# Short full-stationary matmuls between the plain f32 products of layer 1's first eight tiles of a two-layer decoder trunk

## The chip, the cores and the metric

The kernel runs on all 8 cores of one Trainium2 chip, with no exchange between them. The time is the device time of the slowest core in microseconds. TensorE is called PE in the profile (PEld for its weight loads), VectorE is DVE, ScalarE is ACT, SyncE is SP, which issues the DMAs here.

## What is computed

Two layers of a sandwich-normalised mixer, on 512 prompt positions and on 8 sequences of 4 sampled positions. In short:

```python
h = RMSNorm(x) * norm_pre                      # per layer
z = h @ w_in                                   # 2048 -> 5120: q, k, v, gate_A, x_B, gate_B, u, v_C, gate_C
A = sliding-window attention (rotary, sinks) over q, k, v
B = pooling over windows 2/4/8/16 of x_B, then a 128x128 product per group
C = u * (lower-triangular 128x128 mix of LayerNorm(v_C) + bias)
y = concat(A * silu(gate_A), B * silu(gate_B), C * silu(gate_C)) @ w_out
x = x + RMSNorm(y) * norm_post
```

Also returned are the last keys, values and pooling rows of each layer, and the normalised v_C of the sampled positions. All inputs and outputs are f32.

## The kernel before

**Split of the work.** Each core takes 64 prompt positions and one sampled sequence of 4, and computes the 256 positions before its own as well, so that layer 1 needs nothing from other cores. Layer 0 thus has 196 to 324 columns of activations, layer 1 only 68 (its own) to 196 (keys and values). Activations lie with the features on the partitions: `h[:, k, :]` holds features 128k to 128k+127 of all columns.

**Tiles.** Each layer has 56 tiles of 128 output features (`NB`), each with a contraction over 2048 = 16 steps of 128 (`KT`). Tiles 0 to 3 are keys and values (`VS0` is 4), 4 to 7 the v_C features, `Q0` = 8 on the queries and the rest, and tiles 40 to 55 (`OUT0` on) the output projection. The weights of a tile come in two halves of 512 KB each by DMA, issued by SP in `load_half` (line 596) into raw buffers, 5 of them in layer 0 and up to 15 in layer 1; a buffer's DMA waits until its last user is done.

**Three kinds of products.** In layer 0, and in layer 1 from tile 8 on, each weight half is split into a high and a low part in f32r, by ACT (`w_hi`, line 1006) and DVE (`w_lo`, line 1300), and PE makes three f32r products of the parts. In layer 0 the weights are stationary (lines 901 to 906). In layer 1 from tile 8 on the activations are stationary and the weights stream by in 512 columns (`group_half`, lines 880 to 882), with 5 buffers for split halves. The first eight tiles of layer 1 are neither split nor grouped: PE multiplies the raw f32 weights (stationary, 128x128) with the f32 activations `h` in one call, line 898. The profile shows such a plain call as two weight loads and two matmuls of the same columns.

**Order on PE.** It is written out in one program. Layer 1 starts with `keep_warm` (16 plain matmuls of 64 columns into a side bank, line 709). For tiles 0 to 3 the loop runs over the 16 steps k outside and the four tiles b inside, with 196 columns, one PSUM bank `Z[b]` each. For tiles 4 to 7 it runs tile by tile over the 16 steps i, with 132 columns. `side_jobs(n, k)` puts the short jobs (sums, transposes, attention, pooling) between the products by a fixed plan; they write the four banks `B`. In this stretch they write banks 0, 1 and 3. Bank `B[2]` is also the one that `keep_warm` writes.

**Waits around the change.** Each step k of tiles 0 to 3 waits for `h_ready` (ACT, line 1142). The finished step pairs free raw buffers (`kv_used`), the halves of tiles 4 to 7 do so with `half_used`; SP waits on both. ACT and DVE take the finished tiles out of PSUM (lines 1162 and 1343) after `z_ready`.

Of the kernel before, what the change touches and what calls it, by code (L numbers as in the profile page):

```python
# [25 lines left out]
F32R = mybir.dt.float32r  # L26
# [7 lines left out]
KT = D // P  # L34
# [65 lines left out]
SPLIT_AFTER = (0, 1, 3, 5, 7, 9, 11, 13)  # L100

WARM = (12, 5, 16)

ADDS = 2 * KT - 3

# [5 lines left out]
def grouped(l, n):  # L111

    return l == DEPTH - 1 and n >= Q0


def group(n):
    return (n - Q0) // 4
# [100 lines left out]
def dual(l, n):  # L218

    return l == 0 and n >= VS0 and 2 * (NCOL - first_col(l, n)) <= 512  # L220
# [39 lines left out]
def program(nc, xt, w_units, cos_t, sin_t, mask_t, smask_t, inv_t, wmask_t, tri_t, ident_t, g_pre_t, g_post_t, g_row,  # L260
            kc, vc, kc_rows, vc_rows, state_t, sink_t, ssink_t, pool_w, pscale_t, ln_g, ln_b, wt_t, wts_t, bs_t,
            y_out, k_out, v_out, pool_out, vn_out, nk_s, nv_s):
    with ExitStack() as ctx:
        ctx.enter_context(nc.allow_non_contiguous_dma(reason="small parameters and the last columns of a few tiles"))

        def sb(name, shape, dt=F32):
            return ctx.enter_context(nc.sbuf_tensor(name, shape, dt))
# [31 lines left out]
        ident, ones = sb("ident", [P, P]), sb("ones", [P, P])  # L299
# [60 lines left out]
        B = [ctx.enter_context(nc.psum_tensor(f"side{j}", [P, 512], F32)) for j in range(4)]  # L360
# [84 lines left out]
        def evacuated(eng, l, n):  # L445

            if n in (2, 3):
                eng.wait_ge(k_ready, l * 2 + n - 1)
            elif l and n >= GB0:
                eng.wait_ge(silu_ready, parts_done(l, n - GB0))  # L450
            else:
                eng.wait_ge(evac_done, evacuations(l, n))
# [15 lines left out]
        def bank_read(eng, l, n):  # L468

            if n < VS0:  # L470
                eng.wait_ge(kv_raw, l * VS0 + n + 1)
            elif dual(l, n) and n < OUT0:
                eng.wait_ge(z_free, duals(n))
            else:
                evacuated(eng, l, n)
# [220 lines left out]
        def _(pe):  # L696
            pe.wait_ge(set_up, 2)
            for l in range(DEPTH):
# [7 lines left out]
                def keep_warm(count):  # L706

                    for _ in range(count):
                        pe.matmul(B[2][:, 0:CB], ones[:, :], ones[:, 0:CB], start=True, stop=True)  # L709

                def xsum(_):

                    if l == 0:
                        pe.wait_ge(acc_done, KT - 1)
                    else:
                        pe.wait_ge(x_sum_done, KT - 1)
                    return pe.matmul(side.bank("xsum", 0)[:, kv0:NCOL], ones[:, :], acc[:, kv0:NCOL], start=True, stop=True)
# [8 lines left out]
                def ysum(_):  # L726
# [3 lines left out]
                    if l < DEPTH - 1:  # L730
                        keep_warm(WARM[1])
                    pe.wait_ge(sq_ready, (l + 1) * 2 * KT)
# [115 lines left out]
                def side_jobs(n, k):  # L848
                    for key in PLANS[l].get((n, k), ()):
                        side.wait_free(*key)  # L850
                        side.filled(jobs[key[0]](key[1]), *key)

                def landed(n, hf):

                    if (l, n, hf) in SPLITS:
                        low_ready(pe, (l, n, hf))
                    else:
                        slot, use = LANDS[(l, n, hf)]
                        pe.wait_ge(w_landed[slot], 16 * use)

                def group_half(n, hf):

                    c0 = first_col(l, n)
                    slot = WHERE[(l, n, hf)]
                    landed(n, hf)
                    for kk in range(2):
                        k = 4 * (n % 4) + 2 * hf + kk
                        for j in range(2 * k, 2 * k + 2):
                            side_jobs(n, 2 * (j - 8 * (n % 4)))
                            side_jobs(n, 2 * (j - 8 * (n % 4)) + 1)  # L870
                        if n < OUT0:
                            hi, lo = (h2[:, k, part, c0 - NCOL + NF[1] + XB_LEAD:] for part in range(2))
                        else:
                            hi, lo = (mixed(l, k, part) for part in range(2))
                        if OUT0 <= n < OUT0 + 4:

                            pe.wait_ge(mix_ready, parts_done(l, k))
                        o = group_bank(n)[0:NCOL - c0, :]
                        w_h, w_l = (v[slot][:, kk * 4:(kk + 1) * 4, :] for v in (w_hi, w_lo))
                        pe.matmul(o, hi, w_h, start=(k == 0), stop=False)  # L880
                        pe.matmul(o, hi, w_l, start=False, stop=False)  # L881
                        mm = pe.matmul(o, lo, w_h, start=False, stop=(k == KT - 1))  # L882
                    mm.then_inc(half_used if (l, n, hf) in HALVES else group_done, 1)
# [11 lines left out]
                def product(out, n, i, j, hf, rhs, two=False):  # L895

                    if l:
                        return pe.matmul(out, w[LANDS[(l, n, hf)][0]][:, j, :], rhs(None), start=(i == 0), stop=(i == KT - 1))  # L898
                    hi, lo = (v[WHERE[(l, n, hf)]][:, j, :] for v in (w_hi, w_lo))
                    if two:  # L900
                        pe.matmul(out, hi, rhs(None), start=(i == 0), stop=False)  # L901
                        out = out[:, 0:out.shape[1] // 2]
                    else:
                        pe.matmul(out, hi, rhs(0), start=(i == 0), stop=False)  # L904
                        pe.matmul(out, hi, rhs(1), start=False, stop=False)  # L905
                    return pe.matmul(out, lo, rhs(0), start=False, stop=(i == KT - 1))  # L906

                def columns(k, c0):

                    def rhs(part):  # L910
                        if l:
                            return h[:, k, c0 - WIN:NCOL - WIN]
                        return hs[:, k, :, c0:NCOL] if part is None else hs[:, k, part, c0:NCOL]
                    return rhs
# [10 lines left out]
                if l:  # L925
                    bank_read(pe, l - 1, NB - 1)
                keep_warm(WARM[2 * l])
                for k in range(KT):
                    (n, hf), kk = divmod(k // 2, 2), k % 2
                    if l == 0 and k < 2:  # L930
                        if k == 0:
                            pe.wait_ge(lo_first, 1)
                        else:
                            landed(n, hf)
                    elif kk == 0:
                        landed(n, hf)
                    side_jobs(KV0, k)
                    pe.wait_ge(h_ready, l * KT + k + 1)
                    for b in range(VS0):
                        mm = product(Z[b][:, 0:NCOL - kv0], n, k, kk * 4 + b, hf, columns(k, kv0))  # L940
                        if k == KT - 1:
                            mm.then_inc(z_ready, 1)
                    if kk == 1 and k < KT - 1:
                        mm.then_inc(kv_used, 1)

                for n in range(VS0, NB):
                    side_jobs(n, -1)
                    if grouped(l, n):
                        q = group(n)
                        if n == Q0:  # L950
                            pe.wait_ge(h2_ready, KT // 4)
                        if n % 4 == 0 and q < 2:

                            evacuated(pe, l, VS0 + q)
                        elif n % 4 == 0 and n < OUT0 + 8:

                            pe.wait_ge(zt_ready, q - 1)
                        elif n % 4 == 0:

                            evacuated(pe, l, GA0 + 3 if n < OUT0 + 12 else OUT0 - 1)  # L960
                        group_half(n, 0)
                        if n % 4 == 0 and 0 < q <= group(OUT0):
                            group_turn(q - 1)
                        group_half(n, 1)
                        continue
                    bank_read(pe, l, n - NZ)
                    c0 = first_col(l, n)
                    two = dual(l, n)
                    for i in range(KT):
                        if i % HK == 0:  # L970
                            landed(n, i // HK)
                        side_jobs(n, i)
                        if n == OUT0:

                            pe.wait_ge(mix_ready, i + 1)

                        mm = product(Z[n % NZ][:, 0:(NCOL - c0) * (2 if two else 1)], n, i, i % HK, i // HK,
                                     columns(i, c0) if n < OUT0 else mixers(i), two)
                        if i == HK - 1:
                            mm.then_inc(half_used, 1)  # L980
                    mm.then_inc(z_ready, 1)
                side_jobs(NB - 1, KT)

# [841 lines left out]
```

## Time and profile before

| | us |
|---|---|
| timed runs, median of 2 | 561.51 (556.89 and 566.13) |
| profiled execution, its own time | 555.61 |
| its span (slowest core, core 0) | 553.8 |
| spans of the 8 cores | 544.1 to 553.8 |
| PE busy / PE weight loads busy | 523.9 / 446.4 |
| DVE busy / ACT busy | 415.4 / 370.8 |

The profiled execution's own time is 1.8 us above the span of its slowest core. PE is busy for 95% of the span. An average over the span mixes stages with different limits, so the stage of the change is to be read by itself. Matmuls overlap in the records (a start is followed by the next start before its own end), so what one costs is the distance between starts and not its duration.

### The profile page before, as it was taken

What the parts mean: (1) busy time and instruction counts of PE and PEld (TensorE: products, weight loads), DVE (VectorE), ACT (ScalarE), POOL (GpSimd) and SP (SyncE); (2) the same over time, 40 slices, a digit from 0 to 9 for tenths busy, and PEclk for the clock granted to TensorE, in tenths of its full rate; (3) what the DMA queues carried; (4) which work ended last, traced back from release to release, by engine and by line L of the source; (5) the groups of instructions that cost most, each with busy time, mean ns of one, the idle gap of its engine ahead of it and who ended that gap; (6) DMA issues with size and microseconds to landing.
All of it is one profiled execution on the core that took longest, in us unless ns stands there. A gap on an engine that the chain in (4) does not pass through costs nothing.

```text
span 553.8 us, 9170 instructions; the slowest of 8 cores (544.1 to 553.8 us)
## 1 busy us (share of the span) xinstructions
PE 523.9 (95%) x3290; PEld 446.4 (81%) x3290; DVE 415.4 (75%) x783; ACT 370.8 (67%) x686; POOL 0.5 (0%) x8
## 2 busy tenths in 40 slices
PE   6999999999989999999999999999988889998994
PEld 6999999978878899999999999997654456665552
DVE  2888576878997857778666667656898987697875
ACT  4777586776866675566755545467667787687962
POOL 0000000000000000000000000000000000000000
PEclk9999999989998999999999999999999899999998
DMA  8977789995455569899899849899999998999992
GB/s 214 317 187 220 215 194 222 231 255 157 131 151 150 153 129 255 214 234 251 200 238 220 233 107 249 237 260 298 275 319 307 320 334 251 287 236 309 319 265 61
DMA packets 46740, 127.48 MB, mean 230 GB/s; under 512 B 8392, under 2 KB 16088, under 8 KB 46624
## 3 DMA queue, kind: packets, MB, share of 16 engines
q1 hardware_dynamic: 46464, 126.72, 83.0%
q8 instruction: 26, 0.43, 0.3%
q10 hardware_dynamic: 232, 0.18, 0.2%
q14 instruction: 18, 0.15, 0.1%
HBM read 125.63 MB, written 1.77 MB: 230 GB/s over the span
## 4 chain that ended last, share of the span: by engine, by line
PE 63%; DMA 14%; DVE 12%; ACT 6%; issue 4%; DVEq 0%; SPq 0%; ACTq 0%
PE z L901 21%; PE z L906 13%; DMA w<-in_w_units 7%; DMA x<-in_w_units 7%; PE z L898 5%; DVE w_lo L1300 5%; PE z L880 4%; PE z L882 4%; PE z L881 4%; PE z L904 3%; PE z L905 3%; ACT w_hi L1006 3%; PE side L704 1%; PE side L709 1%; DVE prob L1453 1%
## 5 line engine op out<-in xcount | busy, mean ns | idle before, releaser
L1300 DVE TENSOR_TENSOR w_lo<-w,w_hi 128x1024 fp32r<-128x1024 f32 (+1 forms) x151 | 183.3, 1219 | 62.1 <-ACT w_hi L1006 59.7
L906 PE MATMUL z<-hs,w_lo 128*128 128x196 f32 (+3 forms) x768 | 202.3, 263 | 0.0
L901 PE MATMUL z<-hs,w_hi 128*128 128x392 f32 (+1 forms) x640 | 198.6, 374 | 1.7 <-DVE w_lo L1300 1.6
L1006 ACT ACTIVATE w_hi<-w 128x1024 fp32r<-128x1024 f32 (+1 forms) x151 | 158.2, 1051 | 53.9 <-PE z L906 27.8
L906 PEld LDWEIGHTS z<-hs,w_lo 128*128 128x128 f32 x768 | 148.6, 194 | 0.0
L901 PEld LDWEIGHTS z<-hs,w_hi 128*128 128x128 f32 x640 | 121.4, 190 | 8.1 <-issue 7.1
L880 PE MATMUL z<-w_hi,h 128*68 128x512 f32 (+1 forms) x128 | 53.2, 416 | 3.7 <-DVE w_lo L1300 3.7
L881 PE MATMUL z<-w_lo,h 128*68 128x512 f32 (+1 forms) x128 | 51.3, 401 | 0.0
L882 PE MATMUL z<-w_hi,h 128*68 128x512 f32 (+1 forms) x128 | 51.2, 400 | 0.0
L1300 DVE TENSOR_TENSOR w_lo<-x,w_hi 128x1024 fp32r<-128x1024 f32 x33 | 39.3, 1220 | 6.5 <-ACT w_hi L1006 6.2
L904 PE MATMUL z<-hs,w_hi 128*128 128x324 f32 (+1 forms) x128 | 39.6, 309 | 3.6 <-DVE w_lo L1298 3.6
L1006 ACT ACTIVATE w_hi<-x 128x1024 fp32r<-128x1024 f32 x33 | 34.1, 1053 | 8.5 <-DMA x<-in_w_units 5.0
L905 PE MATMUL z<-hs,w_hi 128*128 128x324 f32 (+1 forms) x128 | 39.1, 305 | 0.0
L901 PE MATMUL z<-mix_late,w_hi 128*128 128x392 f32 x128 | 38.2, 362 | 0.0
L1016 ACT ACTIVATE zl<-z 128x196 f32<-128x196 f32 (+1 forms) x48 | 15.8, 329 | 33.2 <-PE z L906 33.2
L906 PE MATMUL z<-mix_late,w_lo 128*128 128x196 f32 x128 | 32.3, 252 | 0.0
L880 PEld LDWEIGHTS z<-w_hi,h 128*68 128x68 f32 (+1 forms) x128 | 18.3, 143 | 15.9 <-issue 6.2
L904 PEld LDWEIGHTS z<-hs,w_hi 128*128 128x128 f32 x128 | 25.2, 197 | 3.9 <-DVE w_lo L1298 3.8
L882 PEld LDWEIGHTS z<-w_hi,h 128*68 128x68 f32 (+1 forms) x128 | 18.3, 143 | 12.2 <-issue 1.0
L880 PE MATMUL z<-w_hi,mix 128*68 128x512 f32 x64 | 25.3, 395 | 2.1 <-DVE mix L1306 1.5
L881 PEld LDWEIGHTS z<-w_lo,h 128*68 128x68 f32 (+1 forms) x128 | 18.4, 144 | 9.0 <-issue 0.6
L882 PE MATMUL z<-w_hi,mix 128*68 128x512 f32 x64 | 25.2, 394 | 0.0
(203 smaller groups left out, 761.7 us busy)
## 6 DMA issues: line engine op xcount, KB each, us to landing
w<-in_w_units SPq DMA_DIRECT2D x160, 512.0 KB, 7.0
x<-in_w_units SPq DMA_DIRECT2D x36, 512.0 KB, 13.7
mix<-in_w_units SPq DMA_DIRECT2D x18, 512.0 KB, 11.7
vn<-in_w_units SPq DMA_DIRECT2D x9, 512.0 KB, 11.4
x<-in_xt SPq DMA_DIRECT2D x7, 324.0 KB, 10.4
w<-in_w_units SPq DMA_DIRECT2D x2, 256.0 KB, 7.8
poolw<-in_pool_w SPq DMA_DIRECT2D x2, 256.0 KB
lnp<-in_ln_g SPq DMA_DIRECT2D x2, 256.0 KB
```

The costliest lines, as they stand in the source:

```text
L704: return pe.transpose(out, src, ident[0:src.shape[0], 0:src.shape[0]])
L880: pe.matmul(o, hi, w_h, start=(k == 0), stop=False)
L881: pe.matmul(o, hi, w_l, start=False, stop=False)
L882: mm = pe.matmul(o, lo, w_h, start=False, stop=(k == KT - 1))
L898: return pe.matmul(out, w[LANDS[(l, n, hf)][0]][:, j, :], rhs(None), start=(i == 0), stop=(i == KT - 1))
L901: pe.matmul(out, hi, rhs(None), start=(i == 0), stop=False)
L904: pe.matmul(out, hi, rhs(0), start=(i == 0), stop=False)
L905: pe.matmul(out, hi, rhs(1), start=False, stop=False)
L906: return pe.matmul(out, lo, rhs(0), start=False, stop=(i == KT - 1))
L1006: act.activation(w_hi[WHERE[(l, n, hf)]][:, c:HK, :], w[slot][:, c:HK, :], ACT.Copy).then_inc(w_hi_ready, 1)
L1016: act.activation(zl[:, n % 2, 0:c], Z[n % NZ][:, c:2 * c], ACT.Copy).then_inc(lo_ready, 1)
L1300: dve.tensor_tensor(w_lo[WHERE[at]][:, c:HK, :], w[LANDS[at][0]][:, c:HK, :], w_hi[WHERE[at]][:, c:HK, :].bitcast(F32), ALU.subtract).then ...
```

## The change

A new helper `pause(i)` issues one matmul of a full 128x128 stationary (the table `ones`, taken as f32r) on 16 columns, into the first 16 columns of side bank `B[2]`, and only in layer 1 and for odd i. In tiles 0 to 3 it is called with the tile's number b after each product, and so acts after b = 1 and b = 3 of each of the 16 steps. In tiles 4 to 7 it is called with the step i after each product but the last, and so acts after i = 1, 3, ... 13. Nobody reads what it writes, and no semaphore hangs on it. Line numbers of the changed kernel from there on are higher by 2 to 9.

```diff
+PAUSE = 16
...
+                def pause(i):
+
+                    if l and i % 2:
+                        pe.matmul(B[2][:, 0:PAUSE], ones[:, :].bitcast(F32R), ones[:, 0:PAUSE].bitcast(F32R), start=True, stop=True)
+
...
                         mm = product(Z[b][:, 0:NCOL - kv0], n, k, kk * 4 + b, hf, columns(k, kv0))
                         if k == KT - 1:
                             mm.then_inc(z_ready, 1)
+                        pause(b)
                     if kk == 1 and k < KT - 1:
                         mm.then_inc(kv_used, 1)
...
                         if i == HK - 1:
                             mm.then_inc(half_used, 1)
+                        if i < KT - 1:
+                            pause(i)
                     mm.then_inc(z_ready, 1)
```

On PE, around a group of transposes in the first of tiles 4 to 7 (`vz` are the finished values, `h,w` a plain product), there stands before:

```order
L898 MATMUL z<-h,vn 128x196 x8
L898 MATMUL z<-h,w 128x132 x17
L704 MATMUL side<-ident,vz 128x128 x4
L704 MATMUL side<-ident,vz 64x128 x2
L704 MATMUL side<-ident,vz 4x128 x2
L898 MATMUL z<-h,w 128x132 x15
```

and now:

```order
L716 MATMUL side<-ones 128x16
L905 MATMUL z<-h,w 128x132 x3
L706 MATMUL side<-ident,vz 128x128 x4
L706 MATMUL side<-ident,vz 64x128 x2
L706 MATMUL side<-ident,vz 4x128 x2
L905 MATMUL z<-h,w 128x132
L716 MATMUL side<-ones 128x16
L905 MATMUL z<-h,w 128x132 x2
```

Nothing has changed places. After each second product of a tile stands the short matmul, and where one tile's last products meet the next tile's first there are three or more products between two of them. No other engine's instructions differ.

## Rows read from the trace of the kernel before

**Rows 1.** The page: busy time of each engine.
```profile
PE 523.9 (95%) x3290; PEld 446.4 (81%) x3290; DVE 415.4 (75%) x783; ACT 370.8 (67%) x686; POOL 0.5 (0%) x8
```

**Rows 2.** Engines by stretch, core 0: us, busy and instructions, PE clock, DMA share.
```profile
339.80:377.20 37.40, 37.37 (x270) 37.21 (x271) 25.67 (x74) 23.36 (x62) 0.00 (x0) 1.00 0.91 251
...
400.00:420.00 20.00, 16.29 (x74) 9.78 (x73) 19.24 (x39) 13.81 (x16) 0.00 (x0) 1.00 0.99 299
420.00:440.00 20.00, 16.55 (x79) 9.48 (x77) 18.17 (x46) 14.62 (x25) 0.00 (x0) 0.91 1.00 330
```

**Rows 3.** Line 898 on core 0: its matmuls, and what PE waited for there.
```profile
L898 PE MATMUL z<-h,w x160: 276/304/404, 339.8 to 375.4; 128*128 128x196 f32 x80, 128*128 128x132 f32 x80
L898 PE MATMUL z<-h,x x48: 276/329/329, 353.2 to 377.2; 128*128 128x196 f32 x32, 128*128 128x132 f32 x16
...
  issue: 0.2, 1
```

**Rows 4.** SP's longest waits, 339 to 378 us, core 0.
```profile
SPq L596 <- PE z L898: 24.4, 14, 2.6
```

**Rows 5.** The chain of waits, core 0: start, us, what.
```profile
336.26 3.52 PE side L709 x32
339.83 16.16 PE z L898 x96
...
366.33 3.39 PE z L898 x30
```

**Rows 6.** PE in order of time around a pooling product in layer 0 (start, us).
```profile
173.82 0.25 PE L906 MATMUL z<-hs,w_lo 128*128 128x196 f32 x1
173.91 0.36 PE L901 MATMUL z<-hs,w_hi 128*128 128x392 f32 x1
174.11 0.25 PE L906 MATMUL z<-hs,w_lo 128*128 128x196 f32 x1
174.20 0.52 PE L821 MATMUL side<-mix,poolw 128*128 128x196 f32 x2
...
174.73 0.25 PE L906 MATMUL z<-hs,w_lo 128*128 128x196 f32 x1
```

**Rows 7.** The weight loads at the same place.
```profile
174.11 0.30 PEld L821 LDWEIGHTS side<-mix,poolw 128*128 128x128 f32 x2
174.39 0.19 PEld L901 LDWEIGHTS z<-hs,w_hi 128*128 128x128 f32 x1
```

**Rows 8.** PE around side jobs of other stationary shapes, and line 842's own row.
```profile
167.20 0.25 PE L906 MATMUL z<-hs,w_lo 128*128 128x196 f32 x1
167.38 0.29 PE L813 MATMUL side<-pst,cv 128*64 128x16 f32 x2
...
201.85 0.38 PE L842 MATMUL side<-wts,vn 4*128 4x4 f32 x2
202.16 0.45 PE L901 MATMUL z<-hs,w_hi 128*128 128x392 f32 x1
202.44 0.25 PE L906 MATMUL z<-hs,w_lo 128*128 128x196 f32 x1
...
L842 PE MATMUL side<-wts,vn x16: 247/258/268, 201.8 to 477.3; 4*128 4x4 f32 x16
```

**Rows 9.** Line 880's matmuls on cores 0, 6 and 5, in this order.
```profile
L880 PE MATMUL z<-w_hi,h x128: 387/394/694, 377.2 to 497.8; 128*68 128x512 f32 x112, 128*84 128x512 f32 x16
L880 PE MATMUL z<-w_hi,h x128: 387/393/701, 378.1 to 496.3; 128*68 128x512 f32 x112, 128*84 128x512 f32 x16
L880 PE MATMUL z<-w_hi,h x128: 387/392/660, 371.1 to 489.2; 128*68 128x512 f32 x112, 128*84 128x512 f32 x16
```

**Rows 10.** Spans and mean granted clock of cores 0 and 6.
```profile
core 0: 553.8 us, clock 0.983
...
core 6: 551.4 us, clock 0.983
```

**Rows 11.** ACT's longest waits for DMA in one group, after 377 us, core 0.
```profile
ACT w_hi L1006 <- DMA mix<-in_w_units: 6.8, 5, 2.6
```

## The prediction

> **What bounds the kernel now.** I read the totals first, then the engines by stretch, then the line that the change touches, and last the chain of waits. The totals say that PE is busy for 523.9 us of 553.8 [rows 1], which alone doesn't say that it is the limit of this stretch. The stretch does: from 339.8 to 377.2 us, between the first and the last plain product of layer 1, PE is busy for 37.37 of 37.40 us at a granted clock of 1.00, the 2.4 GHz level, while DVE has 25.67, ACT 23.36 and the DMA engines a share of 0.91 [rows 2]. Line 898 has 256 records there, two for each of 128 products, 64 of 196 and 64 of 132 columns; the one idle time that PE had before any of them is 0.2 us [rows 3]. Others wait for PE: SP 24.4 us in 14 waits for a raw buffer [rows 4]. So nothing in this stretch can hide time that is added to PE. The chain of waits runs through it on PE too, in pieces of 96 and 30 records of line 898 [rows 5].
>
> After it the picture is mixed: from 400 to 440 us DVE is busy for 19.24 and 18.17 of 20 us, the DMA share is 0.99 and 1.00, and PE is idle for 3.7 and 3.5 us [rows 2]. Whether a delay at 377 us reaches the end is decided there.
>
> **How many are added.** Tiles 0 to 3: 16 steps with two short matmuls each, 32. Tiles 4 to 7: seven each, 28. Together 60, each with one load of 128 stationary columns and 16 moving columns. They have no wait and no reader, and their bank isn't used by another job of the stretch, so only PE's own time counts.
>
> **What one costs.** The trace has no f32r matmul of 16 columns on a full stationary. Four rows bound it.
>
> First, the columns. A pass of a plain product of 196 columns takes 16.16 / 96 = 0.168 us, one of 132 columns 3.39 / 30 = 0.113 us [rows 5]; an f32r matmul of 196 columns is followed by the next start after 0.09 us (173.82 to 173.91, and 174.11 to 174.20) [rows 6]. By that 16 columns are at most 0.09 x 16 / 196 = 0.007 us, next to nothing.
>
> Second, the load. The warm-up matmuls ahead of layer 1 have 64 columns; by the pace of the plain passes of 196 they would follow each other after some 0.055 us. They do so after 3.52 / 32 = 0.110 us [rows 5]. Hence a stationary load of 128 columns takes 0.11 us, runs beside the matmul ahead of it, and one load at most is ahead. In a plain pass of 0.168 or 0.113 us it is hidden, just so in the second case. Around the short matmul this changes: its own load hides behind the last pass of the product before it; the load of the next product can begin only when the short matmul takes its stationary over, and has nothing but 0.007 us to hide behind. So each short matmul puts 0.11 us between two products.
>
> Third, the change of kind, from plain f32 to f32r and back. In layer 0 a plain pooling product of 196 columns stands between f32r products. From one low product to the next it is 0.29 us without it (173.82 to 174.11) and 0.62 us with it (174.11 to 174.73) [rows 6]. The difference, 0.33 us, is the two passes' own columns, 2 x 0.168. Their loads begin at 174.11 and the f32r load after them at 174.39 [rows 7], in the running of the matmul ahead. Crossing over therefore costs nothing beyond the 0.11 us, for a stationary of the same 128x128 shape, as here.
>
> Fourth, against it: at side jobs with other shapes the loads are not ahead. The step from line 906 to line 813 is 0.18 us (167.20 to 167.38) where 0.09 is usual. Behind line 842, whose second matmul begins about 201.97 (the pair's 0.38 us less the 0.26 of one), the next begins at 202.16, 0.19 us later, and the one after it 0.28 us on, where 0.20 is usual (173.91 to 174.11) [rows 6, 8]. All three on each short matmul would be 0.09 + 0.19 + 0.08 = 0.36 us. Those jobs change the rows or the columns of the stationary; the short matmul doesn't.
>
> I take 0.11 us, the row of the same shape, with 0.007 and 0.36 as the ends. The stretch grows by 60 x 0.11 = **6.6 us**, to 44.0 us. 32 x 0.11 = 3.5 us of that fall on tiles 0 to 3.
>
> The Trainium skill, page "TensorE: Matmul & The Clock Gate", section "Wait — 56ns, not 53.3ns?", says that starts of matmuls never come closer than about 25 ns however few the columns are; an estimate by that page alone, with loads left out, would be 60 x 0.025 = 1.5 us. The warm-up row at 0.110 us speaks against it as a price.
>
> **What becomes of 6.6 us.** From the first to the last grouped product on layer-1 activations (line 880) it is 118.2 us on core 6 (378.1 to 496.3) and 118.1 us on core 5 (371.1 to 489.2), though they begin it 7 us apart; core 0 takes 120.6 us (377.2 to 497.8) [rows 9]. From there to the end it is 55.1 us on core 6 and 56.0 us on core 0 [rows 9, 10]. A core that comes later thus ends later by the same amount, with all its idle time of PE inside: those waits are for DVE and ACT, whose work follows PE's, and shift with it. Core 0 has 2.4 + 0.9 = 3.3 us more than core 6, and there ACT waits for DMA, 6.8 us in the longest group alone [rows 11]. These transfers start when PE frees buffers, so they shift as well, but the stretch now takes 44.0 us for the same bytes, and its DMA share falls from 0.91 to about 0.91 x 37.4 / 44.0 = 0.77; transfers then land sooner after their issue, and some of the 3.3 us may be won back.
>
> So core 6 comes to 551.4 + 6.6 = 558.0 us, core 0 to 553.8 + 6.6 = 560.4 us or down to 557.1 us. The slowest core ends between 558.0 and 560.4; I take the middle, 559.2, which is 5.4 us over 553.8. With the 1.8 us around the span that is 561.0 us against the profiled 555.61, or **+1.0%**. The two timed runs before are 556.89 and 566.13 with a median of 561.51; on the lower one the sum is 562.3 us, on the median 566.9. I forecast **562 us**, from the profiled run and the timed run next to it.
>
> **Rivals.** (a) *Both loads hide.* If PE fetched the load after the short one ahead too, only the columns were left, 60 x 0.007 = 0.4 us, and the profiled run would give 556.0 us. Against it stands the pace of 0.110 us of the warm-up. Chance 0.07. The Trainium skill (same page, section "Step-by-step: what each phase is for") lets PE pull loads ahead of running matmuls in a window of 64 instructions, which could be read so; the warm-up row bears out one load ahead and no more.
>
> (b) *The delay is swallowed.* PE's 7.2 us of idle time in 400 to 440 us [rows 2] is as long as the delay. If the DMA stream set the end on the slowest core, and not PE's arrival, the time would stay 555.6 to 557 us. For it speaks the DMA share near 1.00; against it that cores 5 and 6 take the same 118 us from different starts. Chance 0.08.
>
> (c) *PE drains around each short matmul.* The mechanism of line 842 at every place, if it is the kind of product and not the shape that stops the load from going ahead: 60 x 0.36 = 21.6 us, 577.2 us. With the loss on the far side alone, 0.19 + 0.08, it is 16.2 us and 571.8 us. It makes the kernel slower by over 2% from 11.1 / 60 = 0.185 us each. The pooling product speaks against it, but that is a long one in whose columns something may hide. Chance 0.13.
>
> (d) *Faster.* It would take PE running quicker elsewhere. The clock in the stretch is 1.00 already, so nothing is to be had there; in 420 to 440 us it is 0.91 [rows 2], a loss of 1.8 us at most, and even with it back the 6.6 us stand against it. Chance 0.02.
>
> **How the numbers follow.** The forecast has 0.70, the rivals 0.30. The range goes from 556, which takes in (a) and (b), to 573, which takes in the drained far side of (c) and the higher of the timed runs with 5.4 us more. Outside lie the full drain and a faster kernel. About 2% is what a measurement of this kernel can tell from no change: slower by more than that are (c), 0.13, and 0.01 of the forecast; within it is 0.84; faster 0.02.
>
> **What would show it.** On the changed kernel's trace, 60 matmuls of 16 columns in layer 1 on every core; the start of the next product about 0.11 us after each; 44 us from the first to the last plain product with PE still busy throughout; a DMA share near 0.77 there; 118 us again for the first to the last line of the grouped products (line 887 then). If the stretch grows by 6.6 us and the span doesn't, (b) is right. If it grows by 16 us or more, it is (c). A granted clock other than 1.00 in the stretch would upset the whole sum.

## The result, and the profile after

| | before | changed |
|---|---|---|
| median of runs, us | 557.2 (12 runs, from 554.19) | 563.02 (13 runs, from 560.8) |
| ratio to before | | 1.0118, 95% interval 1.0080 to 1.0156 |
| profiled execution, own time / span, us | 555.61 / 553.8 | 563.21 / 561.4 |

The change costs 1.2%, which is 6.6 us on 557.2; the interval goes from 4.5 to 8.7 us. The medians of all runs lie 5.8 us apart. The forecast was +1.0% and 562 us. Single executions in which the cores of one die ran at a lower granted clock than those of the other, or that took over 1.5% longer than the fastest of their kernel, are left out of every ratio here.

The cores view of the changed kernel; core 2 is now the slowest, beside it cores 5 and 6 (before [rows 10]):

```profile
core 2: 561.4 us, clock 0.985
...
core 5: 553.5 us, clock 0.989
core 6: 559.6 us, clock 0.980
```

The plain products and the short matmuls (line 898 is now 905, the short ones are line 716), on core 2. Columns: duration ns min/median/max, first and last start in us, forms:

```profile
L905 PE MATMUL z<-h,w x160: 276/329/413, 340.0 to 381.7; 128*128 128x196 f32 x80, 128*128 128x132 f32 x80
L905 PE MATMUL z<-h,x x48: 276/329/413, 355.5 to 383.9; 128*128 128x196 f32 x32, 128*128 128x132 f32 x16
...
L716 PEld LDWEIGHTS side<-ones x60: 190/190/190, 340.5 to 383.4; 128*128 128x128 f32 x60
L716 PE MATMUL side<-ones x60: 257/310/310, 340.6 to 383.4; 128*128 128x16 f32 x60
```

There are 60, and the stretch runs from 340.0 to 383.9 us, 43.9 us against 37.4 [rows 3]. The engines in just this stretch on core 2 (columns: us; busy us and instructions of PE, PEld, DVE, ACT and POOL; PE clock; DMA share; GB/s), first before and then after:

```profile
335.10:372.40 37.30, 37.30 (x269) 37.11 (x270) 25.47 (x74) 24.24 (x63) 0.00 (x0) 1.00 0.84 235
```
```profile
340.00:383.90 43.90, 43.90 (x329) 43.82 (x330) 25.45 (x74) 24.14 (x63) 0.00 (x0) 1.00 0.92 232
```

PE is busy all of it at a clock of 1.00. On this core the DMA share rose, from 0.84 to 0.92, at nearly the same GB/s. On the seven others it was 0.75 to 0.82 after the change, against 0.83 to 0.93 before. Core 0, the slowest core before [rows 2], now shows:

```profile
340.10:384.00 43.90, 43.90 (x329) 43.81 (x330) 25.46 (x74) 24.13 (x63) 0.00 (x0) 1.00 0.77 223
```

The bytes of the stretch aren't the same as before: 251 GB/s over 37.4 us are 9.4 MB on core 0, and 223 GB/s over 43.9 us are 9.8 MB; on core 2 it is 8.8 and 10.2 MB.

Two of the short matmuls in order of time, core 2, PE and then its weight loads:

```profile
345.22 0.31 PE L716 MATMUL side<-ones 128*128 128x16 f32 x1
345.39 0.91 PE L905 MATMUL z<-h,w 128*128 128x196 f32 x4
346.00 0.31 PE L716 MATMUL side<-ones 128*128 128x16 f32 x1
```
```profile
345.19 0.19 PEld L716 LDWEIGHTS side<-ones 128*128 128x128 f32 x1
345.36 0.63 PEld L905 LDWEIGHTS z<-h,w 128*128 128x128 f32 x4
```

From one short matmul to the next it is 0.78 us. The four passes between them take 4 x 0.168 = 0.67 us at the pace of [rows 5], so each short one adds 0.11 us. The load of the short one begins at 345.19, beside the last pass ahead of it. That of the next product begins at 345.36, 0.03 us ahead of that product's own start, so nothing long is left for it to run beside. (Starts are modelled: the short matmul's stands at 345.22, 0.03 us after its load began, though that load takes longer. The distance from one to the next is what can be read.)

What follows the stretch, line 887 on cores 2, 6, 5 and 0, to be read against [rows 9]:

```profile
L887 PE MATMUL z<-w_hi,h x128: 387/395/692, 383.9 to 504.7; 128*68 128x512 f32 x112, 128*84 128x512 f32 x16
```
```profile
L887 PE MATMUL z<-w_hi,h x128: 387/394/695, 382.3 to 504.4; 128*68 128x512 f32 x112, 128*84 128x512 f32 x16
```
```profile
L887 PE MATMUL z<-w_hi,h x128: 387/394/700, 379.5 to 497.7; 128*68 128x512 f32 x112, 128*84 128x512 f32 x16
```
```profile
L887 PE MATMUL z<-w_hi,h x128: 387/394/702, 384.1 to 502.2; 128*68 128x512 f32 x112, 128*84 128x512 f32 x16
```

Core 5 takes 118.2 us as before and core 0 118.1 us, where it had 120.6. Core 2 takes 120.8 us and core 6 122.1 us. The engines over just these grouped products, on cores 5, 2 and 6, tell the two apart:

```profile
379.50:497.70 118.20, 111.01 (x553) 67.94 (x552) 101.31 (x183) 89.66 (x141) 0.00 (x0) 0.97 0.94 295
```
```profile
383.90:504.70 120.80, 110.96 (x553) 67.75 (x552) 101.56 (x183) 89.66 (x141) 0.00 (x0) 0.97 0.97 283
```
```profile
382.30:504.40 122.10, 113.93 (x553) 69.66 (x552) 101.52 (x183) 89.85 (x141) 0.00 (x0) 0.94 0.96 285
```

Core 2 has the busy time of core 5 and 2.6 us more idle time of PE. Core 6 has a clock of 0.94 in place of 0.97 and 2.9 us more busy time, so most of its extra is clock. On the slowest core, core 2, some time is still lost to DMA, as on core 0 before. Its waits, first SP's in the stretch (33.1 us against 24.4 on core 0 before [rows 4]) and then ACT's for DMA behind it (`w_hi`, line 1006 before, is line 1016 now):

```profile
SPq L598 <- PE z L905: 33.1, 15, 3.0
```
```profile
ACT w_hi L1016 <- DMA w<-in_w_units: 7.3, 9, 2.5
...
ACT w_hi L1016 <- DMA x<-in_w_units: 5.0, 10, 1.3
...
ACT w_hi L1016 <- DMA mix<-in_w_units: 3.7, 4, 2.5
```

### The profile page after: what moved, and what is told of

The parts are those of the page before. It is cut to its first block, busy times and chain, and to the rows that moved or that the text cites. A ratio compares the mean times of both kernels' runs of the same rounds, so it can differ in the third digit from the quotient of the medians.

```text
span 561.4 us, 9290 instructions; the slowest of 8 cores (550.7 to 561.4 us)
## 1 busy us (share of the span) xinstructions
PE 530.6 (95%) x3350; PEld 453.4 (81%) x3350; DVE 415.5 (74%) x783; ACT 370.9 (66%) x686; POOL 0.5 (0%) x8
## 4 chain that ended last, share of the span: by engine, by line
PE 65%; DMA 13%; DVE 11%; ACT 6%; issue 3%; SPq 1%; DVEq 0%; ACTq 0%
PE z L908 21%; PE z L913 12%; PE z L905 7%; DMA w<-in_w_units 6%; DVE w_lo L1310 5%; PE z L887 4%; PE z L889 4%; PE z L888 4%; DMA mix<-in_w_units 4%; PE z L911 3%; DMA x<-in_w_units 3%; PE z L912 3%; ACT w_hi L1016 3%; PE side L706 1%; PE side L711 1%
## 5 line engine op out<-in xcount | busy, mean ns | idle before, releaser
L887 PE MATMUL z<-w_hi,mix 128*68 128x512 f32 x64 | 25.3, 395 | 3.0 <-DVE mix L1316 1.5
L905 PE MATMUL z<-h,w 128*128 128x196 f32 (+1 forms) x160 | 27.1, 322 | 0.1
## 6 DMA issues: line engine op xcount, KB each, us to landing
mix<-in_w_units SPq DMA_DIRECT2D x18, 512.0 KB, 10.2
```

## The experiments

All but one, which is the kernel before itself, change the short matmuls or where they stand. In each diff "-" is the changed kernel. They ran in four sets; each set had runs of the kernel before beside it and was on another chip. "Stretch" is the time from the first to the last plain product, as above.

**128 columns in place of 16.**

```diff
-PAUSE = 16
+PAUSE = 128
```

> The 60 short matmuls get 128 moving columns in place of 16; nothing else changes. Theory (the load sets the price: the next product's weight load of 0.11 us starts when the short matmul takes the array over): 128 columns of f32r run in about 0.06 us (0.09 us per 196), still under 0.11, so the stretch from the first to the last plain product stays at 43.9 us and the time at that of the changed kernel (ratio to before 1.01). Rival (the price is issue and columns): eight times the columns, 60 x 0.05 = 3 us more, a stretch of 47 us.

Measured on core 3 of the trace:

```profile
L905 PE MATMUL z<-h,w x160: 276/329/404, 340.2 to 382.0; 128*128 128x196 f32 x80, 128*128 128x132 f32 x80
L905 PE MATMUL z<-h,x x48: 276/329/383, 355.7 to 384.2; 128*128 128x196 f32 x32, 128*128 128x132 f32 x16
```

The stretch is 44.0 us: eight times the columns are free, since they run under the load that is open anyway. The ratio, 0.9883 (0.9827 to 0.9940), is not the 1.01 expected. The kernel before took 566.09 us in this set, 9 us more than in the result above, and the last experiments bear on why; the median here is 560.93 us, 2 us from that of the changed kernel.

**Plain f32 short matmuls.**

```diff
-                        pe.matmul(B[2][:, 0:PAUSE], ones[:, :].bitcast(F32R), ones[:, 0:PAUSE].bitcast(F32R), start=True, stop=True)
+                        pe.matmul(B[2][:, 0:PAUSE], ones[:, :], ones[:, 0:PAUSE], start=True, stop=True)
```

> The 60 short matmuls are plain f32 and not f32r: two loads and two passes of 16 columns each. Theory (load): each load behind a short pass stands open, 2 x 0.11 us each, so the stretch is 37.4 + 60 x 0.22 = 50.6 us, and the kernel about 13 us slower than before (ratio 1.023). Rival (it is the change of kind between f32 and f32r that costs the 0.11 us): with plain ones there is no change of kind, the stretch is at or below 43.9 us.

```profile
L905 PE MATMUL z<-h,w x160: 276/329/413, 341.8 to 389.8; 128*128 128x196 f32 x80, 128*128 128x132 f32 x80
L905 PE MATMUL z<-h,x x48: 276/329/413, 359.5 to 392.5; 128*128 128x196 f32 x32, 128*128 128x132 f32 x16
```

The stretch is 50.7 us on core 4, 13.3 us more than before: two loads each, 0.22 us. The rival of the change of kind is out. The median was 568.2 us; the ratio of 1.0043 (1.0013 to 1.0073), where 1.023 was expected, belongs to the same set as the one above.

**A stationary of 32 columns.**

```diff
-                        pe.matmul(B[2][:, 0:PAUSE], ones[:, :].bitcast(F32R), ones[:, 0:PAUSE].bitcast(F32R), start=True, stop=True)
+                        pe.matmul(B[2][0:32, 0:PAUSE], ones[:, 0:32].bitcast(F32R), ones[:, 0:PAUSE].bitcast(F32R), start=True, stop=True)
```

> The stationary of the short matmuls has 32 columns in place of 128 (output on 32 partitions), f32r, 16 moving columns. Theory (what stands open is the load of the next product, 128 columns whatever the short one has): still 0.11 us each, a stretch of 43.9 us. Rival 1 (the short matmul's own load is the price): a quarter of it, 0.03 us each, a stretch of 39 us. Rival 2 (another stationary width stops loads from going ahead, as around line 813): 0.2 us or more each, a stretch of 49 us or more.

Line 716's loads on core 5, and the plain products' last rows:

```profile
L905 PE MATMUL z<-h,w x160: 276/329/413, 341.3 to 383.0; 128*128 128x196 f32 x80, 128*128 128x132 f32 x80
L905 PE MATMUL z<-h,x x48: 276/329/413, 356.8 to 385.2; 128*128 128x196 f32 x32, 128*128 128x132 f32 x16
...
L716 PEld LDWEIGHTS side<-ones x60: 110/110/110, 341.8 to 384.7; 128*32 128x32 f32 x60
```

The short matmul's own load is recorded with 110 ns in place of 190, and the stretch is 43.9 us all the same. So its own load is hidden, and what is paid is the load behind it. Nor does another number of columns in the stationary keep the loads from going ahead. The median was 559.95 us, the ratio in the same set 0.9872 (0.9842 to 0.9901).

**A stationary of 32 rows.**

```diff
-                        pe.matmul(B[2][:, 0:PAUSE], ones[:, :].bitcast(F32R), ones[:, 0:PAUSE].bitcast(F32R), start=True, stop=True)
+                        pe.matmul(B[2][:, 0:PAUSE], ones[0:32, :].bitcast(F32R), ones[0:32, 0:PAUSE].bitcast(F32R), start=True, stop=True)
```

> The stationary of the short matmuls has 32 rows in place of 128 (32 partitions of both operands), 128 columns. Theory (a stationary of other rows makes PE finish what runs before it loads, as around line 842 in the trace before): up to 0.36 us each, a stretch of 37.4 + 60 x 0.27 to 0.36 = 54 to 59 us and a ratio to before of 1.03 to 1.04. Rival (those gaps came from something else at these side jobs): 0.11 us each as with 128 rows, a stretch of 43.9 us.

PE in order of time on core 3, then its loads:

```profile
345.67 0.27 PE L716 MATMUL side<-ones 32*128 32x16 f32 x1
345.87 0.93 PE L905 MATMUL z<-h,w 128*128 128x196 f32 x4
346.73 0.27 PE L716 MATMUL side<-ones 32*128 32x16 f32 x1
```
```profile
345.67 0.18 PEld L716 LDWEIGHTS side<-ones 32*128 32x128 f32 x1 [0.23 <-issue]
345.87 0.63 PEld L905 LDWEIGHTS z<-h,w 128*128 128x128 f32 x4
```

From one to the next it is 1.06 us, 0.39 us more than the four passes, and by the stretch it is (61.1 - 37.4) / 60 = 0.40 us each. Here the load of the short matmul doesn't begin beside the pass ahead (the loads sit idle for 0.23 us) but with the short matmul itself, and the next load begins 0.20 us later, together with its own product. The stretch was 61.1 us (336.3 to 397.4), above the 54 to 59 expected. The median was 577.95 us and the ratio in the same set 1.0185 (1.0132 to 1.0237), where 1.03 to 1.04 was expected. The full drain of line 842 is real, and it comes with another number of rows, as it did there; my 0.36 us for it was 0.04 low. The Trainium skill, page "TensorE: Matmul & The Clock Gate", section "LDWEIGHTS (loading the stationary operand)", says that a load with 32 rows takes as long as one with 128 rows; the loads' records agree, 181 against 190 ns. So what costs here comes with the change of rows and isn't a longer load.

**After every product.**

```diff
-                    if l and i % 2:
+                    if l:
```

> A short matmul after every plain product (for tiles 4 to 7 all but the last of a tile): 64 + 60 = 124 instead of 60. Theory (each costs a load of 0.11 us, and PE's delay reaches the end): the stretch is 37.4 + 124 x 0.11 = 51.0 us, the spans of cores that don't wait for DMA 13.6 us longer than before, the ratio to before about 1.023. Rival (part of a delay is swallowed behind the stretch): the stretch is the same, and the time grows by clearly less than twice that of the changed kernel.

```profile
L905 PE MATMUL z<-h,w x160: 276/329/413, 336.4 to 384.8; 128*128 128x196 f32 x80, 128*128 128x132 f32 x80
L905 PE MATMUL z<-h,x x48: 276/329/413, 354.1 to 387.5; 128*128 128x196 f32 x32, 128*128 128x132 f32 x16
```

51.1 us on core 5, so 13.7 / 124 = 0.11 us each; ratio 1.0252 (1.0203 to 1.0301), which is 14.0 us on 555.19. I ran it a second time:

> The kernel with 124 short matmuls, a second time. Theory: a stretch of 51.0 us, a ratio of 1.025 as before where the clock of the kernel before holds. In a set where it doesn't, more short matmuls than the changed kernel has keep the clock at 0.98 to 0.99 on more cores, and the ratio is about 1.00; if they don't, cores at 0.93 to 0.94 appear here too.

Ratio 1.0271 (1.0227 to 1.0316), 15.0 us on 555.12, with a stretch of 51.1 us again. All cores of its trace had 0.980 or more, so nothing is told about the clock.

**Only in tiles 0 to 3.**

```diff
-                        if i < KT - 1:
-                            pause(i)
```

> Only the 32 short matmuls of tiles 0 to 3 stand, those of tiles 4 to 7 are out. Theory: 32 x 0.11 = 3.5 us, a stretch of 40.9 us, and a ratio to before of 1.006. Rival (the price lies mostly on the 132-column products, whose passes of 0.113 us are just as long as a load and have nothing to spare): clearly less than half of the changed kernel's 6.5 us.

```profile
L905 PE MATMUL z<-h,w x160: 276/329/413, 336.5 to 375.6; 128*128 128x196 f32 x80, 128*128 128x132 f32 x80
L905 PE MATMUL z<-h,x x48: 276/329/413, 352.0 to 377.4; 128*128 128x196 f32 x32, 128*128 128x132 f32 x16
```

The stretch is 40.9 us (336.5 to 377.4, core 0); ratio 1.0065 (1.0041 to 1.0089), 3.6 us for 32 short matmuls. The 28 in tiles 4 to 7 thus cost the other half. Once more:

> The kernel with the 32 short matmuls of tiles 0 to 3 alone, a second time, beside a fresh set of the kernel before. Theory: a stretch of 40.9 us and a ratio of 1.006 wherever the kernel before holds its clock. In the set where the kernel before was traced with two pairs of cores at 0.81 from the plain products on, the fall began in tiles 0 to 3; if it is these products that draw the clock down there, short matmuls between them alone keep it up through tiles 0 to 3, and in such a set the ratio is 1.00 or below. If the set shows no such cores, nothing is told about it.

Ratio 1.0069 (1.0039 to 1.0099), 3.8 us on 555.12, and a stretch of 41.0 us. This set too held its clock.

**The same 60 elsewhere**, in the output tiles of layer 1 instead of the first eight.

```diff
                         mm = pe.matmul(o, lo, w_h, start=False, stop=(k == KT - 1))
+                        if n >= OUT0 and k < KT - 1:
+                            pause(1)
...
-                        pause(b)
...
-                        if i < KT - 1:
-                            pause(i)
```

> The same number of short matmuls, 60, of the same shape, but none in the first eight tiles: they stand behind the third product of each step in the output tiles of layer 1 (line 882 before), where the stationary has 68 columns and passes have 512. Theory (the price is the load of the next stationary, here 68 columns and so about 0.11 x 68 / 128 = 0.06 us): the 60 cost 3.5 us of PE and the ratio to before is 1.005. Rival 1 (a fixed price of 0.11 us): 6.6 us and a ratio of 1.012. Rival 2 (the end is set by the weight stream there, not by PE): no longer than before, ratio 1.000.

Line 887 in the output tiles, core 5 of this kernel, and then line 880 on core 5 of the kernel before:

```profile
L887 PE MATMUL z<-w_hi,mix x64: 387/426/435, 491.3 to 540.5; 128*68 128x512 f32 x64
```
```profile
L880 PE MATMUL z<-w_hi,mix x64: 387/392/430, 489.9 to 535.4; 128*68 128x512 f32 x64
```

49.2 us against 45.5: 3.7 us for 60, 0.06 us each, which is what 0.11 us for 128 columns gives for a stationary of 68. The ratio is 1.0062 (1.0027 to 1.0097), 3.4 us. The same instruction costs half as much where the stationary behind it is half as wide. And the output tiles are bound by PE as well, though the DMA engines have a share of 0.8 there: the rival of the weight stream, by which the time would have stayed the same, is out.

**Before, changed, and a sparse one, traced in one set.** Because of the odd ratios of the first four experiments I ran three kernels together: the kernel before as an experiment, the changed one, and one with `i % 4 == 3` in place of `i % 2`.

> The kernel before, unchanged, run as an experiment of its own, with a trace. In the first set of experiments the runs of the kernel before took 563 to 570 us with a granted clock of about 0.94 on four or more cores, where the changed ones beside them showed 0.98 to 0.99 and took 560 us. Theory (the clock belongs to that set of runs and not to the kernel): ratio 1.000 to the kernel before, and in the trace a clock of 1.00 in the stretch of the plain products. Rival (the plain products without short matmuls between them draw the clock down): where the clock is 0.94 on a core, the stretch of line 898 shows it below 1.00 and is longer than 37.4 us.

> The changed kernel, unchanged, beside the kernel before. Theory (PE's added loads are all there is): a stretch of 43.9 us, a clock of 1.00 in it, a ratio of 1.012. Rival (the short matmuls keep the clock up where it would fall): where the kernel before has cores at 0.94, this one has none, and the ratio is below 1.00; where it has none, 1.012.

> A short matmul after every fourth product only: 16 in tiles 0 to 3 and 12 in tiles 4 to 7, 28 in all. Theory: 28 x 0.11 = 3.1 us, a stretch of 40.5 us and a ratio of 1.006. Rival of the run before: if fewer short matmuls hold the clock as well, it is faster than the kernel before wherever that has cores at 0.94.

The medians were 566.99, 573.03 and 571.89 us; the shared runs of the kernel before had 578.01, 11 us more than the same kernel in the first of these. So no time of this set can be compared, and no ratio could be formed; only its traces and clocks tell something. Two cores of the trace of the kernel before, then two of the changed one's:

```profile
core 0: 548.0 us, clock 0.990
...
core 3: 563.9 us, clock 0.937
```
```profile
core 0: 550.4 us, clock 0.992
...
core 2: 567.8 us, clock 0.937
```

The kernel before on its core 3, first its plain products, then by stretch (columns as above):

```profile
L898 PE MATMUL z<-h,w x160: 309/322/405, 340.3 to 381.7; 128*128 128x196 f32 x80, 128*128 128x132 f32 x80
L898 PE MATMUL z<-h,x x48: 309/375/375, 354.9 to 383.8; 128*128 128x196 f32 x32, 128*128 128x132 f32 x16
```
```profile
340.00:345.00 5.00, 4.94 (x31) 4.84 (x30) 5.00 (x19) 4.38 (x14) 0.00 (x0) 1.00 1.09 318
345.00:350.00 5.00, 5.00 (x30) 5.00 (x29) 5.00 (x19) 4.14 (x12) 0.00 (x0) 0.91 0.67 230
350.00:355.00 5.00, 5.00 (x27) 5.00 (x26) 2.70 (x10) 2.18 (x7) 0.00 (x0) 0.81 0.54 147
...
480.00:500.00 20.00, 20.00 (x88) 13.10 (x87) 13.35 (x15) 13.27 (x17) 0.00 (x0) 0.81 0.83 260
```

And the changed kernel's core 2, in its plain stretch and after:

```profile
336.90:380.80 43.90, 43.90 (x329) 43.81 (x330) 25.46 (x74) 24.14 (x63) 0.00 (x0) 1.00 0.83 232
410.00:420.00 10.00, 10.00 (x42) 6.46 (x40) 9.70 (x19) 5.77 (x6) 0.00 (x0) 0.83 0.99 279
500.00:520.00 20.00, 18.66 (x75) 11.11 (x74) 16.73 (x17) 14.20 (x16) 0.00 (x0) 0.81 0.99 261
```

In the trace of the kernel before, four cores (2, 3, 6 and 7) fell to a granted clock of 0.81 within the plain products and stayed near it up to the output tiles; on core 3, PE had been busy at 1.00 for all but 0.06 us of the 5 us before. In the changed kernel's trace the plain products ran at 1.00 on all eight cores. Two cores fell later, among the grouped products, and stayed low through the output tiles, so they ended at 567.8 and 566.9 us, later than the four of the kernel before (561.3 to 564.5). With 28 short matmuls, core 2 was at 0.98 in 340 to 345 us and at 0.81 from 345 us on, in the plain products again, and core 3 fell there too.

Over all runs of this set, the 11 of the kernel before had four or six cores with a mean clock below 0.945. The 6 of the changed kernel had none in one run, two in four and four in one; the 6 with 28 short matmuls had two in four runs and six in two. In the first set all 13 runs of the kernel before had at least two such cores, and 12 of them four or more, while 20 of the 22 runs of the four kernels beside it had none below 0.977. The other two had a whole die at 0.85 to 0.90, as one of the 13 had at 0.81 to 0.84. That explains the odd ratios of the first set: it is the kernel before that was slow there.

## Why the prediction was right or wrong

**What bounds the stretch** was right: PE busy for 43.90 of 43.90 us at 1.00.

**The price** was right: 0.11 us each, 6.5 us in the stretch for a sum of 6.6. The experiments on it agree with the load of the *next* stationary, and with none of the rivals tried: more columns cost nothing, a second load doubles it, a narrower stationary of its own changes nothing, and a narrower stationary behind it halves it. One reading on the way was wrong: I put the late loads at lines 813 and 842 down to a change of rows or of columns. A change of rows does it (0.40 us), one of columns doesn't (43.9 us with 32 columns); what made the extra 0.09 us ahead of line 813 stays open.

**Rival (a)**, both loads hidden, is out by the 43.9 us. **Rival (c)**, the drain, is what a stationary of other rows does, 0.40 us; a full stationary of the other kind doesn't cause it.

**What becomes of the 6.6 us** was right in the main: most or all of it reaches the end. The term I took off, 1.2 us as the middle between nothing and 2.4, isn't borne out and isn't refuted either. The ratio gives 6.6 us, with 4.5 to 8.7 as its interval, and the forecast 5.4 lies in it. Where the kernel before held its clock, the time follows the number of short matmuls: 32, 60 and 124 of them give 3.6, 6.6 and 14.0 us, each 0.11 us, and the repeats of 32 and 124 give 3.8 and 15.0. The stretch alone grows by 3.5, 6.5 and 13.7 us, so nothing is seen to come back, but each of these times is uncertain by 1 us or more. **Rival (b)**, the swallowed delay, is out.

On core 0, for which I argued it, things went as I had said they might. Its DMA share fell to 0.77, it lost no time in the grouped products any more (118.1 us for 120.6) and 0.7 us more behind them, ACT waited 7.3 us for DMA in the three groups above in place of 17.4, and its span was 558.9 us, between 557.1 and 560.4. But another core was now the slowest. Core 2 took up the stretch at 340.0 us where it had 335.1 in the trace before, and in the grouped products PE was idle on it for 2.6 us more than on core 5, with 16.0 us of such waits of ACT. The weak step was to take the loss of one core in one trace for a property of the slowest core: which core loses time to DMA, and how late each comes to the stretch, differs from one execution to the next. That the bytes of the stretch stay the same was wrong too, and the share of 0.77 on core 0 is in part luck, as its bytes rose by 4%. Why the transfers are slow on some cores and not on others stays open. That cores shift as a whole was right, 118.2 us on core 5.

That 562 us lies so near the median of 563.02 is partly luck as well: the two timed runs that I had were 556.89 and 566.13 us, and the choice of the lower one was borne out only by the later median of 557.2.

**Rival (d)**, faster, was argued too narrowly. I said that nothing is to be had from the clock in the stretch since it is 1.00 there. That is so in the trace I had, and in the runs the result rests on. It isn't so in every set: in the first set of experiments the two kernels closest to the changed one, with 128 columns and with a stationary of 32 columns, took 560.93 and 559.95 us against 566.09 of the kernel before. The changed kernel itself didn't run in that set. The chance of 0.02 rested on one trace of one chip; that the runs behind the result kept a clock of 1.00 in the stretch, on which I had said the whole sum hangs, was luck.

## What to carry to other kernels

A matmul put between others costs what it leaves uncovered, and that is mostly the weight load of the one *behind* it: one load at most is ahead in these traces, so between products long enough to hide a load a short matmul costs the load of the next stationary (0.11 us for 128 columns, 0.06 us for 68), whatever its own size up to 128 columns, and 0.40 us if it has 32 rows between products of 128. Where PE is busy throughout and later stages only wait for work that follows from PE's, such time reaches the end, as far as these runs can tell in full, even if those stages show idle time as long as the delay. A ratio from one set of runs holds for the granted clock of that set: look at the clock of every core first.

## What the runs showed that I had not expected

In some sets the clock falls during the plain f32 products. At a granted clock of 0.81, between PE's two levels of 1.2 and 2.4 GHz, the kernel before needed 43.5 us for its 128 plain products on core 3 (340.3 to 383.8) where core 0 of the same trace needed 37.3, and 125.1 us (383.9 to 509.0) for what takes 118.2 there. The short matmuls cost about as much, 6.5 us, but the plain products between them kept their clock in every trace with 60 of them. So did the rest of the kernel in 20 of the 22 runs of the first set; in the set with the three kernels five of the six runs of the changed one had two or four cores with a low mean clock, and its trace shows that the fall came later on. The Trainium skill, page "TensorE: Matmul & The Clock Gate", section "Seeing it yourself", describes a current limit that takes the whole die to 13/16 of the clock, which is 0.81, once three of its cores run dense matmuls. The level agrees with the rows. The reach doesn't: here cores 2 and 3 fell to 0.81 while 0 and 1 of the same die had a mean clock of 0.99 over the whole kernel, and likewise 6 and 7 but not 4 and 5 (0.98 and 0.99). Whether it is the short gaps that help, or something in the short matmuls themselves, wasn't tried. Only two sets had the fall, each on its own chip, and in the other two sets, on two other chips, only 1 of the 29 runs of the kernel before had it, so the chip may decide whether it happens at all. Within each of the two sets the runs are few, so that the short matmuls are what holds the clock is likely but not shown.
